# Steps 1 to 5 of a fused encoder layer in an order of their own, and the first feed-forward tile begun in mid step 6

## The chip, the cores and the metric

One Trainium2 chip, all 8 cores, the same program on each with its own data. The time is device microseconds of the slowest core. A core has a matmul engine (TensorE, PE in the profile; PEld is its weight load), VectorE (DVE), ScalarE (ACT), GpSimd (POOL) and SyncE (SP). The last two only issue transfers here.

## The reference

One layer of a hybrid encoder, for a prompt (4 sequences of 8192 frames of 1024 channels) and for 8 short sample sequences of 32 frames with caches:

```
mods = Linear(SiLU(c))                        # shift, scale, gate, twice
h = RMSNorm(x) * (1 + scale1) + shift1
z = h @ w_in                                  # mLSTM q k v o i f, attention q k v
h_m = RMSNorm(mlstm_chunkwise(q, k, v, i, f)) * sigmoid(o)    # 4 heads of 128
attn = band_attention(aq, ak, av, sinks)      # 8 heads of 64, own chunk and 2 before
x = x + gate1 * (concat(h_m, attn) @ w_out)
h2 = RMSNorm(x) * (1 + scale2) + shift2
x = x + gate2 * (relu(h2 @ w_up)**2 @ w_down)
```

The outputs are both results, and for both groups the newest keys and values and the state of the mLSTM.

## The kernel before

Each core has one half of one prompt sequence (4096 frames, `NBLK` = 32 blocks of 128) and one sample sequence. A first stage (up to some 240 us) runs through the half in front for the mLSTM state alone. Then a loop over steps `k` = 0 to 37 does everything else. Step 0 has the sample block, steps 1 to 32 have one prompt block each. Every engine has its own program of the same loop (`tensor_program`, `scalar_program`, `vector_program`), written out by hand: the order in which the helpers are called is the order of the work, and semaphores hold the engines together.

The helpers that matter here, with PE's first. `aq` (line 235, like `vv`, `oo`, `akvg`) projects the attention queries of the block and opens the step. `qk` (line 317) is called for q and for k. `mt(k - 1)` (435) transposes the mixed heads of the block before, ScalarE copies them to `mixT`, and `wo(k - 1, half)` (445) is their output projection in two halves, which VectorE adds to the residual in `x2` (951). `qtr`, `ktr` transpose, `scores` (363) and `lg` (413) are the logits of the two mixers, `state` (399) and `num` (389, 390) belong to the mLSTM, `pv` (425) to the attention, `gates_a`, `gates_b`, `gates_c` (345 to 355) to the running maximum. The first norm of block `k + 2` is `sq1` (ScalarE), `r1` (VectorE), `n1` (PE, 249), `rstd1` (ScalarE), `h1` and `hg` (VectorE). The second norm of block `k - 1` is `sq2`, `r2`, `n2` (255), `rstd2`, `h2` in the same roles. With a tile's fourth block, `h2` also scales and shifts the whole tile of 512 frames, which opens its feed-forward. On VectorE `den`, `mix` and `pvn` normalise the two mixers' results, `kr` and `gates_nf`, `gates_m` serve the next block.

Between these calls stand calls `ffn(k, x)`, with `x` from 1 to 16, that spread a list of feed-forward groups evenly over four steps. The prompt's tile `u` of four blocks has 32 up groups (line 461, 8 matmuls of 128 by 512) and 32 down groups (483) in steps `6 + 4u` to `13 + 4u`, with the next tile's. The list is cut by `ffn_upto`:

```
if 2 <= k <= 5:
    n = 4 * (k - 2) + (x >= 9) + (x >= 11) + (x >= 12) + (x >= 14)
...
u, q = divmod(k - 6, 4)
...
n = len(FL[u]) * (16 * q + x) // 64
```

The sample's feed-forward (lines 470 and 494, 16 groups) fills steps 2 to 5, four in each. It works on slabs of `w_up` and `w_down` that GpSimd's transfers read as f32 and write as bf16 to six slots (`slot_s`: both `fs` buffers, one `h2T` and three parts of `uT`), from which they are also stored to HBM as bf16 (`wup_s`, `wdn_s`; line 1485 loads, 1490 stores). Slab `q` of 6 to 15 is loaded only when the matmuls of slab `q - 6` are through and its store has landed. The prompt's feed-forward reads the bf16 copies through SyncE (line 1577) into the two `fs` buffers; the first such load waits for the store of slab 12, which shares its buffer.

PSUM has eight banks: two (`fring`) for feed-forward groups, six (`ring`, `ring2`) in turn for all else from step 0 on. A call of `claim` waits until the bank's last user is through.

Of the kernel before, what the change touches and what calls it, by code (L numbers as in the profile page):

```python
# [6 lines left out]
F32 = mybir.dt.float32  # L7
BF16 = mybir.dt.bfloat16
AF = mybir.ActivationFunctionType
ALU = mybir.AluOpType  # L10
# [3 lines left out]
KC = 8  # L14
# [15 lines left out]
def build_program(NM, NP):  # L30
# [31 lines left out]
    with es:  # L62
# [115 lines left out]
        def ffn_upto(k, x, pos):  # L178
            if 2 <= k <= 5:
                n = 4 * (k - 2) + (x >= 9) + (x >= 11) + (x >= 12) + (x >= 14)  # L180
                a = pos.get("s", 0)
                pos["s"] = max(a, n)
                return 0, FS[a:n]
            u, q = divmod(k - 6, 4)
            if k < 6 or u >= NMT:
                return u, []
            n = len(FL[u]) * (16 * q + x) // 64
            a = pos.get(u, 0)
            pos[u] = max(a, n)
            return u, FL[u][a:n]  # L190
# [8 lines left out]
        def tensor_program(e):  # L199
# [238 lines left out]
            def wo(k, half):  # L438
                T = Tk(k)
                e.wait_ge(S("a_mt"), k + 1)  # L440
                pb = ring(("wo", k, half), "d_x2", 2 * k + half + 1)
                for cc in range(4):
                    c = 4 * half + cc
                    for kc in range(KC):
                        i = e.matmul(pb[:, cc * 128:cc * 128 + T], lhsT=wout[:, kc, c * 128:(c + 1) * 128], rhs=mixT[:, kc, 0:T], start=(kc == 0), stop=(kc == KC - 1))  # L445
                i.then_inc(S("p_wo"), 1)

            pos = {}
# [95 lines left out]
            ring_state["pool"] = list(range(2, 8))  # L544
            ring_state["at"] = 0

            for k in range(NBLK + 6):
                main = k <= NBLK
                if k == 0:
                    e.wait_ge(S("ld_winb"), 16)  # L550
                if main:
# [7 lines left out]
                    qk(k, C_Q, "q", "a_q", "p_q")  # L559
                ffn(k, 2)  # L560
                if 1 <= k <= NBLK + 1:
                    if k == 1:
                        e.wait_ge(S("d_wout"), 1)
                    wo(k - 1, 0)
                if main:
                    qk(k, C_K, "k", "a_k", "p_k")
                ffn(k, 3)
# [40 lines left out]
        def scalar_program(e):  # L608
# [23 lines left out]
            def sq2(k):  # L632
                T = Tk(k)
                e.wait_ge(S("d_x2"), 2 * k + 2)
                sq_free()
                act(sqf[:, 0:8 * T].rearrange("p (t c) -> p c t", c=KC), x2v(k), AF.Square, "a_sq2")
                last["sq"] = ("d_r2", k + 1)

            def rstd2(k):
# [104 lines left out]
            def mt(k):  # L744
                T = Tk(k)
                e.wait_ge(S("p_mt"), k + 1)
                act(mixT[:, :, 0:T], bank(place[("mt", k)]).bitcast(BF16).rearrange("p (c t) -> p c t", t=128)[:, :, 0:T], AF.Copy, "a_mt")

            def qk(k, key, dst, psem, sem, scale):
                T = Tk(k)  # L750
# [21 lines left out]
            def ex(k, q):  # L772
# [4 lines left out]
                    e.wait_ge(S("p_lg"), 2 * k + kv + 1)  # L777
                if q == 0:
                    e.wait_ge(S("a_krs"), 2 * k + 4)
                sc = 1.0 if k == 0 and ti == 0 else rks[0:Tb, ks, kv:kv + 1]  # L780
                pp = pairs[place[("lg", k, kv)]][0:Tb, :, 256 * ti:256 * ti + 256].rearrange("p b (a t) -> p b a t", t=128)[:, :, :, 0:T]
                act(Pm[q][0:Tb, :].rearrange("p (a b t) -> p b a t", b=2, t=128)[:, :, :, 0:T], pp, AF.Exp, "a_ex", scale=sc)
# [90 lines left out]
            krs(0, 3, TS)  # L873
            kts(2, 3, TS)

            for k in range(NBLK + 6):
                main = k <= NBLK
                end = 1 <= k <= NBLK + 1
                if main:
                    aq_sq(k)  # L880
                    if k > 0:
                        gates_e(k)
# [7 lines left out]
                ffn(k, 2)  # L890
                if main:
                    qk(k, "k", kT, "p_k", "a_k", KSCALE)
                ffn(k, 3)
# [45 lines left out]
        def vector_program(e):  # L939
# [269 lines left out]
            def r2(k):  # L1209
                T = Tk(k)  # L1210
                e.wait_ge(S("a_sq2"), k + 1)
                if k > 0:
                    e.wait_ge(S("d_h2"), k)
                red(rs2[:, 0:T], sqf[:, 0:8 * T].rearrange("p (t c) -> p t c", c=KC), ALU.add, "d_r2")

            def h2(k):
                T = Tk(k)
# [153 lines left out]
            hg(1)  # L1371
            e.wait_ge(S("d_flag"), 3)

            for k in range(NBLK + 6):
                main = k <= NBLK
                end = 1 <= k <= NBLK + 1
                if main:
# [7 lines left out]
                ffn(k, 2)  # L1385
                if end:
                    x2(k - 1, 0)
                ffn(k, 3)
                if end:
                    x2(k - 1, 1)  # L1390
                ffn(k, 4)
# [330 lines left out]
```

## Time and profile before

| what | us |
|---|---|
| median of 3 runs | 1843.7 |
| lowest and highest run | 1842.62, 1846.68 |
| profiled execution, own time | 1838.68 |
| its span, slowest core (core 5) | 1837.1 |
| spans of the eight cores | 1831.2 to 1837.1 |
| PE busy | 1688.6 (92%) |
| VectorE busy | 970.0 (53%) |
| ScalarE busy | 818.0 (45%) |

The span is from the first to the last instruction of a core; the execution's own time has a little around it. A chain of waits goes back from the last instruction and names at each moment what was waited for. Windows give busy time, the granted clock of PE (1.00 is full) and the share of the 16 DMA engines in a stretch. The prediction's times are of core 5, in us from the span's start.

### The profile page before, as it was taken

The page shows a single profiled execution, that of the slowest core. Times are in us where ns is not written, and L with a number is a line of the kernel's source. Part 1 is how long each engine was busy: PE and PEld are TensorE (multiplying, and loading weights), DVE is VectorE, ACT ScalarE, POOL GpSimd, SP SyncE. Part 2 cuts the span into 40 slices and gives each one's busy share as a digit, 9 for nine tenths or more (in the row PEclk, how much of TensorE's full clock was granted, in tenths as well). Part 3 has the DMA queues.
Part 4 walks back from the last instruction along what each step waited for, and adds up shares of the span by engine and source line. Part 5 has one row for each costly group of instructions (what it writes and reads, how often), then busy time and mean ns, then how long its engine had stood idle before and what let it go on. Part 6 is the DMA issues. An engine that isn't in the chain of part 4 may idle for free.

```text
span 1837.1 us, 38422 instructions; the slowest of 8 cores (1831.2 to 1837.1 us)
## 1 busy us (share of the span) xinstructions
PE 1688.6 (92%) x13649; PEld 988.1 (54%) x13649; DVE 970.0 (53%) x2637; ACT 818.0 (45%) x1532; POOL 96.3 (5%) x180
## 2 busy tenths in 40 slices
PE   1689968788999999999999999999999999999997
PEld 0345535665555555555555555555555555555443
DVE  4267566766555465555555555555555555543210
ACT  4568534554543354345434543454345434442210
POOL 2210011110000000000000000000000000000000
PEclk9999987788999999999999999999999999999999
DMA  9899676797223522342234223422342234224543
GB/s 198 198 212 207 144 123 196 145 220 210 104 104 132 170 99 101 132 171 100 100 132 168 102 101 133 167 102 103 128 172 103 104 127 161 93 93 144 186 154 122
DMA packets 49545, 260.09 MB, mean 142 GB/s; under 512 B 5712, under 2 KB 9712, under 8 KB 25680
## 3 DMA queue, kind: packets, MB, share of 16 engines
q1 hardware_dynamic: 25872, 172.79, 27.6%
q0 software_dynamic: 23488, 84.84, 20.1%
q8 instruction: 116, 1.90, 0.4%
q14 instruction: 69, 0.57, 0.1%
HBM read 260.99 MB, written 34.48 MB: 161 GB/s over the span
## 4 chain that ended last, share of the span: by engine, by line
PE 78%; DMA 7%; DVE 5%; ACT 5%; issue 3%; POOL 1%; DVEq 0%; ACTq 0%; POOLq 0%; SPq 0%
PE psp L461 22%; PE psp L483 22%; PE psp L235 13%; PE psp L445 6%; PE psp L317 6%; DMA sb_h2T<-w_ada 2%; DMA wdn_s<-sb_fs 2%; ACT sb_uT L612 2%; DMA wdn_s<-sb_uT 1%; ACT sb_Eo L612 1%; DMA sb_fs<-wup_s 1%; PE psp L435 1%; PE psp L413 1%; DMA sb_xr<-xp 1%; PE psp L425 1%
## 5 line engine op out<-in xcount | busy, mean ns | idle before, releaser
L461 PE MATMUL psp<-sb_h2T,sb_fs 128*128 128x512 bf16 x2048 | 472.9, 379 | 0.9 <-DMA sb_fs<-wup_s 0.9
L483 PE MATMUL psp<-sb_uT,sb_fs 128*128 128x512 bf16 x2048 | 471.4, 379 | 0.0
L483 PEld LDWEIGHTS psp<-sb_uT,sb_fs 128*128 128x128 bf16 x2048 | 193.4, 98 | 205.2 <-issue 2.7
L461 PEld LDWEIGHTS psp<-sb_h2T,sb_fs 128*128 128x128 bf16 x2048 | 192.9, 98 | 205.2 <-issue 4.6
L612 ACT ACTIVATE sb_uT<-psp 128x512 bf16<-128x512 f32 x288 | 172.3, 598 | 240.4 <-PE psp L461 224.2
L951 DVE SCALAR_TENSOR_TENSOR sb_xr<-psp,sb_modT,sb_xr 128x128 f32<-128x128 f32 (+1 forms) x320 | 120.0, 426 | 278.9 <-PE psp L445 154.2
L235 PE MATMUL psp<-sb_win,sb_hT 128*128 128x512 bf16 (+3 forms) x1056 | 235.5, 369 | 7.9 <-ACT sb_PmA L612 7.4
L941 DVE TENSOR_TENSOR sb_uT<-sb_uT 128x512 bf16<-128x512 bf16 x256 | 108.3, 423 | 205.4 <-ACT sb_uT L612 203.8
L235 PEld LDWEIGHTS psp<-sb_win,sb_hT 128*128 128x128 bf16 (+1 forms) x1056 | 105.1, 101 | 115.1 <-issue 21.3
L612 ACT ACTIVATE sb_sq<-sb_xr 128x1024 f32<-128x1024 f32 x48 | 99.0, 2063 | 120.9 <-DVE sb_rs L961 92.8
L445 PEld LDWEIGHTS psp<-sb_PmA,sb_wout 128*128 128x128 bf16 x2112 | 121.2, 98 | 13.2
L317 PE MATMUL psp<-sb_hT,sb_win 128*128 128x128 bf16 (+1 forms) x2112 | 126.9, 218 | 0.7 <-DVE sb_G L941 0.5
L445 PE MATMUL psp<-sb_PmA,sb_wout 128*128 128x128 bf16 (+1 forms) x2112 | 126.7, 218 | 0.0
L235 PE MATMUL psp<-sb_win,sb_uT 128*128 128x512 bf16 (+1 forms) x520 | 125.6, 397 | 0.0
L317 PEld LDWEIGHTS psp<-sb_hT,sb_win 128*128 128x128 bf16 x2112 | 120.1, 98 | 8.4 <-issue 2.0
L612 ACT ACTIVATE sb_Eo<-psp 128x512 f32<-128x512 f32 (+1 forms) x66 | 39.6, 600 | 168.8 <-PE psp L235 168.8
L1533 POOL DMA_DIRECT2D ym<-sb_xr x64 | 34.7, 542 | 1312.1 <-DVE sb_xr L951 1299.8
L612 ACT ACTIVATE sb_PmA<-psp,sb_rks 128x512 bf16<-128x512 f32 (+1 forms) x130 | 86.5, 678 | 18.0 <-PE psp L413 17.9
L961 DVE TENSOR_REDUCE sb_rs<-sb_sq 128x128 f32<-128x1024 f32 (+1 forms) x66 | 78.4, 1188 | 22.7 <-ACT sb_sq L612 22.7
L235 PEld LDWEIGHTS psp<-sb_win,sb_uT 128*128 128x128 bf16 x520 | 51.6, 102 | 60.2 <-issue 10.9
L612 ACT ACTIVATE sb_kT<-psp 128x512 bf16<-128x512 f32 (+1 forms) x33 | 19.4, 588 | 116.7 <-PE psp L317 116.7
L612 ACT ACTIVATE sb_sq<-sb_xb 128x1024 f32<-128x1024 f32 x32 | 66.0, 2064 | 0.0
(214 smaller groups left out, 1755.6 us busy)
## 6 DMA issues: line engine op xcount, KB each, us to landing
sb_fs<-wup_s SPq DMA_DIRECT2D x64, 1024.0 KB, 4.9
sb_fs<-wdn_s SPq DMA_DIRECT2D x64, 1024.0 KB, 5.3
sb_xr<-xp SPq DMA_DIRECT2D x8, 2048.0 KB, 14.5
sb_xb<-xmb SPq DMA_DIRECT2D x32, 512.0 KB, 6.7
ym<-sb_xr POOLq DMA_DIRECT2D x64, 256.0 KB, 4.5
sb_xr<-xm POOLq DMA_DIRECT2D x12, 1024.0 KB, 7.8
sb_fs<-w_ada POOLq DMA_DIRECT2D x24, 256.0 KB, 20.3
sb_h2T<-w_ada POOLq DMA_DIRECT2D x24, 256.0 KB, 20.7
```

The source lines that it names most:

```text
L235: i = e.matmul(pb[0:T, 0:ncols], lhsT=src[:, kc, :], rhs=win[:, kc, c0:c0 + ncols], start=(kc == 0), stop=(kc == KC - 1))
L317: i = e.matmul(pb[:, h * 128:h * 128 + T], lhsT=win[:, kc, c0 + h * 128:c0 + (h + 1) * 128], rhs=hTk(k)[:, kc, :], start=(kc == 0), stop=( ...
L413: i = e.matmul(o, lhsT=kTs[ks][r0:r0 + 64, kv, 0:Tb], rhs=qTs[r0:r0 + 64, 2 * kv:2 * kv + 2, 0:T], start=True, stop=True)
L425: i = e.matmul(pa[0:T, g * 65:(g + 1) * 65], lhsT=Pm[2 * kv + ti][0:Tb, g * 128:g * 128 + T], rhs=vsw[ks][0:Tb, kv, :], start=(ti == 0), s ...
L445: i = e.matmul(pb[:, cc * 128:cc * 128 + T], lhsT=wout[:, kc, c * 128:(c + 1) * 128], rhs=mixT[:, kc, 0:T], start=(kc == 0), stop=(kc == K ...
L461: i = e.matmul(pb, lhsT=fs[q % 2][:, kc, (s % 4) * 128:(s % 4 + 1) * 128], rhs=h2T[u % 2][:, kc, :], start=(kc == 0), stop=(kc == KC - 1))
L483: i = e.matmul(pb, lhsT=w[:, j, :], rhs=uT[:, j, :], start=(j == 0), stop=(j == 31))
L612: i = e.activation(out=out, in_=in_, func=func, **kw)
L941: i = e.tensor_tensor(out=out, in0=a, in1=b, op=op)
L951: i = e.scalar_tensor_tensor(out=out, in0=a, scalar=s, in1=b, op0=op0, op1=op1)
L961: e.tensor_reduce(out=out, in_=a, axis=AX.X, op=op).then_inc(S(sem), 1)
L1533: e.dma_start(out=ym_d[u, c], in_=xr[u % 2][:, c, :]).then_inc(S("st_ya" if c < 4 else "st_yb"), 16)
```

## The change

Steps 1 to 5 get their own order, `early_step(k)`, one for each of PE, ScalarE and VectorE. In it both halves of `wo(k - 1)` stand behind `lg(k)` and ahead of `state(k)`, no longer between the projections. The second norm of block `k - 1` is finished one step later: `sq2(k - 1)` closes ScalarE's step, and `r2`, `n2`, `rstd2`, `h2` follow in the next step as those of block `k - 2`. For it `mixE` and `sqE` are places of their own in `uT` and `PmA`. On VectorE the halves of `x2` go to behind `pm(k, 1)` and behind `chat(k)`, and `hg(k + 2)` to the end. Step 6 keeps the old order, with the second norm of block 4 inserted, and its feed-forward groups 0 to 3 are held back until `ffn(6, 5)`, behind `vv`.

```diff
+        mixE = uT[:, 24:26, :].rearrange("p a b -> p (a b)").rearrange("p (c t) -> p c t", t=128)
+        sqE = PmA[:, :, :].rearrange("p a b -> p (a b)").bitcast(F32)
...
+        early = lambda k: 1 <= k <= 5
+        mix_of = lambda k: mixE if k <= 5 else mixT
+        sq2_of = lambda k: sqE if early(k + 1) else sqf[:, :]
...
-            n = len(FL[u]) * (16 * q + x) // 64
+            n = 0 if k == 6 and x < 5 else len(FL[u]) * (16 * q + x) // 64
...
+            def early_step(k):
+                aq(k)
+                gates_c(k)
+                mt(k - 1)
+                qk(k, C_Q, "q", "a_q", "p_q")
+                qk(k, C_K, "k", "a_k", "p_k")
+                if early(k - 1):
+                    n2(k - 2)
+                vv(k)
+                qtr(k)
+                scores(k)
+                oo(k)
+                ktr(k)
+                n1(ni(k + 2), 128)
+                lg(k)
+                if k == 1:
+                    e.wait_ge(S("d_wout"), 1)
+                wo(k - 1, 0)
+                wo(k - 1, 1)
+                state(k)
+                ffn(k, 9)
+                num(k)
+                ffn(k, 10)
+                akvg(k + 1)
+                ffn(k, 11)
+                pv(k, 0)
+                pv(k, 1)
+                ffn(k, 13)
+                gates_a(k + 1)
+                kt(k + 3, 128)
+                ffn(k, 14)
+                gates_b(k + 1)
+                ffn(k, 16)
...
             def sq2(k):
                 T = Tk(k)
                 e.wait_ge(S("d_x2"), 2 * k + 2)
+                if early(k + 1):
+                    e.wait_ge(S("p_pv"), 2 * (k + 1) + 2)
+                    act(sq2_of(k)[:, 0:8 * T].rearrange("p (t c) -> p c t", c=KC), x2v(k), AF.Square, "a_sq2")
+                    return
...
+            def early_step(k):
...
+                sq1(ni(k + 2), x1v(k + 2), 128)
+                cbf(k)
+                qk(k, "q", qT, "p_q", "a_q", 1.0)
+                qk(k, "k", kT, "p_k", "a_k", KSCALE)
+                if early(k - 1):
+                    rstd2(k - 2)
+                gate_exp(k)
+                kp(k)
+                ex(k, 0)
...
+                kts(k + 3, slot(k + 1), 128)
+                sq2(k - 1)
+                ffn(k, 16)
...
+            def early_step(k):
+                gates_g(k)
+                aq_red(k)
+                aq_norm(k)
+                cr(k)
+                if early(k - 1):
+                    r2(k - 2)
+                r1(ni(k + 2), 128)
+                vprime(k)
+                qts(k)
+                mask(k)
+                if early(k - 1):
+                    h2(k - 2)
+                pm(k, 0)
+                e.wait_ge(S("p_o"), k + 1)
+                h1(ni(k + 2), x1v(k + 2), hTk(k + 2), 128)
+                pm(k, 1)
+                x2(k - 1, 0)
+                pm(k, 2)
+                pm(k, 3)
+                chat(k)
+                x2(k - 1, 1)
+                den(k)
+                ffn(k, 10)
+                gates_z(k + 1)
+                mix(k)
+                kr(k + 1, 128, slot(k + 1))
+                pvn(k)
...
+                gates_nf(k + 1)
+                ffn(k, 12)
+                gates_m(k + 1)
+                ffn(k, 13)
+                hg(k + 2)
+                ffn(k, 16)
```

Two places show how the instructions move. The first is PE in step 3, from the first `qk` on. `sb_hT,sb_win` with 32 matmuls is one `qk`, `sb_PmA,sb_wout` one half of the output projection, `sb_qTs,sb_kTs` the logits, `sb_vx,sb_Kp` is `state`. Before:

```order
L317 MATMUL psp<-sb_hT,sb_win 128x128 x32
L445 MATMUL psp<-sb_PmA,sb_wout 128x128 x32
L317 MATMUL psp<-sb_hT,sb_win 128x128 x32
L445 MATMUL psp<-sb_PmA,sb_wout 128x128 x32
L235 MATMUL psp<-sb_win,sb_hT 128x512 x8
L378 MATMUL psp<-sb_ident_b,sb_qn 128x128 x4
L363 MATMUL psp<-sb_qT,sb_kT 128x128 x4
L235 MATMUL psp<-sb_win,sb_hT 128x512 x8
L370 MATMUL psp<-sb_ident_b,sb_kT 128x128 x4
L249 MATMUL psp<-sb_rs,sb_ones_f 128x128
L413 MATMUL psp<-sb_qTs,sb_kTs 128x256 x8
L399 MATMUL psp<-sb_vx,sb_Kp 128x129 x4
```

The same stretch now:

```order
L322 MATMUL psp<-sb_hT,sb_win 128x128 x64
L260 MATMUL psp<-sb_rs,sb_ones_f 128x128
L240 MATMUL psp<-sb_win,sb_hT 128x512 x8
L383 MATMUL psp<-sb_ident_b,sb_qn 128x128 x4
L368 MATMUL psp<-sb_qT,sb_kT 128x128 x4
L240 MATMUL psp<-sb_win,sb_hT 128x512 x8
L375 MATMUL psp<-sb_ident_b,sb_kT 128x128 x4
L254 MATMUL psp<-sb_rs,sb_ones_f 128x128
L418 MATMUL psp<-sb_qTs,sb_kTs 128x256 x8
L450 MATMUL psp<-sb_uT,sb_wout 128x128 x64
L404 MATMUL psp<-sb_vx,sb_Kp 128x129 x4
```

Both halves of the projection have moved to between the logits and `state`, and the second norm's small matmul (line 260 now) to behind `qk`.

The second place is PE at the start of step 6, from `mt` on; `sb_h2T,sb_fs` is a feed-forward group. Before:

```order
L435 MATMUL psp<-sb_ident_b,sb_mixB 128x128 x4
L461 MATMUL psp<-sb_h2T,sb_fs 128x512 x8
L317 MATMUL psp<-sb_hT,sb_win 128x128 x32
L461 MATMUL psp<-sb_h2T,sb_fs 128x512 x8
L445 MATMUL psp<-sb_PmA,sb_wout 128x128 x32
L317 MATMUL psp<-sb_hT,sb_win 128x128 x32
L461 MATMUL psp<-sb_h2T,sb_fs 128x512 x8
L445 MATMUL psp<-sb_PmA,sb_wout 128x128 x32
L461 MATMUL psp<-sb_h2T,sb_fs 128x512 x8
L235 MATMUL psp<-sb_win,sb_hT 128x512 x8
L461 MATMUL psp<-sb_h2T,sb_fs 128x512 x8
```

Now:

```order
L440 MATMUL psp<-sb_ident_b,sb_mixB 128x128 x4
L322 MATMUL psp<-sb_hT,sb_win 128x128 x32
L450 MATMUL psp<-sb_uT,sb_wout 128x128 x32
L260 MATMUL psp<-sb_rs,sb_ones_f 128x128
L322 MATMUL psp<-sb_hT,sb_win 128x128 x32
L450 MATMUL psp<-sb_uT,sb_wout 128x128 x32
L240 MATMUL psp<-sb_win,sb_hT 128x512 x8
L466 MATMUL psp<-sb_h2T,sb_fs 128x512 x40
```

The first five feed-forward groups stand in one row behind the block's projections.

## Rows read from the trace of the kernel before

**Rows 1.** The page's first line: span and cores.
```profile
span 1837.1 us, 38422 instructions; the slowest of 8 cores (1831.2 to 1837.1 us)
```

**Rows 2.** Chain of waits, 360 to 480 us: start us, us, what.
```profile
396.85 31.05 DMA wdn_s<-sb_fs
...
427.96 12.07 DMA sb_fs<-wup_s
...
440.27 1.89 PE psp L461 x8
...
450.97 1.79 PE psp L445 x32
...
454.49 1.73 PE psp L235 x8
...
473.22 0.90 PE psp L235 x8
```

**Rows 3.** Windows: stretch, busy PE PEld DVE ACT POOL, PEclk, DMA share, GB/s.
```profile
330.00:340.00 10.00, 8.30 (x138) 7.14 (x139) 8.59 (x33) 5.45 (x20) 1.59 (x4) 0.52 0.85 151
360.00:370.00 10.00, 7.85 (x138) 6.96 (x136) 8.41 (x32) 5.73 (x20) 3.17 (x6) 0.50 0.89 217
390.00:400.00 10.00, 7.89 (x146) 7.07 (x142) 8.52 (x29) 5.54 (x17) 2.13 (x4) 0.50 1.00 223
```

**Rows 4.** Windows: step 4, step 6 before its first group, then on.
```profile
370.29:400.89 30.60, 25.38 (x358) 19.92 (x358) 20.62 (x63) 16.06 (x33) 3.19 (x6) 0.78 1.01 220
...
434.66:440.27 5.61, 5.06 (x19) 2.28 (x19) 3.48 (x15) 1.27 (x3) 0.00 (x0) 0.55 1.01 377
440.27:486.60 46.33, 45.52 (x358) 26.70 (x359) 25.45 (x74) 24.46 (x48) 0.00 (x0) 1.00 0.26 96
```

**Rows 5.** Timeline of GpSimd: load of slab 6, store of slab 15.
```profile
329.95 0.54 POOL L1485 DMA_DIRECT2D sb_fs<-w_up  x1 [38.85 <-PE psp L470]
...
424.21 0.53 POOL L1490 DMA_DIRECT2D wdn_s<-sb_uT  x1 [7.97 <-DMA sb_uT<-w_down]
```

**Rows 6.** Timeline of PE: start us, us, operation, [idle before <-releaser].
```profile
279.39 3.50 PE L235 MATMUL psp<-sb_win,sb_hT 128*128 128x512 bf16 x8
...
307.92 3.57 PE L235 MATMUL psp<-sb_win,sb_hT 128*128 128x512 bf16 x8
...
328.37 0.95 PE L470 MATMUL psp<-sb_h2s,sb_fs 128*128 128x32 bf16 x32
...
387.91 0.39 PE L413 MATMUL psp<-sb_qTs,sb_kTs 64*128 64x256 bf16 x4 [1.47 <-ACT sb_Eo L612]
...
394.38 1.92 PE L235 MATMUL psp<-sb_win,sb_hT 128*128 128x264 bf16 x8 [1.04 <-ACT sb_PmA L612]
...
400.89 2.47 PE L235 MATMUL psp<-sb_win,sb_hT 128*128 128x512 bf16 x8
...
434.43 0.37 PE L351 MATMUL psp<-sb_cst,sb_A 128*4 128x128 f32 x1 [2.94 <-DVE sb_A L941]
434.66 3.57 PE L235 MATMUL psp<-sb_win,sb_hT 128*128 128x512 bf16 x8
```

**Rows 7.** Groups of VectorE in steps 3 and 4: busy us, mean ns.
```profile
L961 DVE TENSOR_REDUCE sb_rs<-sb_sq 128x128 f32<-128x1024 f32 x4 | 4.9, 1215 | 2.7 <-ACT sb_sq L612 2.7
L951 DVE SCALAR_TENSOR_TENSOR sb_xr<-psp,sb_modT,sb_xr 128x128 f32<-128x128 f32 x16 | 4.5, 345 | 7.9 <-PE psp L445 7.9
L946 DVE TENSOR_SCALAR sb_hT<-sb_hT,sb_gam,sb_modT 128x128 bf16<-128x128 bf16 x16 | 3.8, 322 | 0.0
...
L941 DVE TENSOR_TENSOR sb_mixB<-psp,sb_st 128x256 bf16<-128x256 f32 x4 | 1.7, 425 | 0.4
```

**Rows 8.** Timeline, step 4: the norm's square, `den`, `mix`.
```profile
385.28 2.06 ACT L612 ACTIVATE sb_sq<-sb_xr 128x1024 f32<-128x1024 f32 x1 [2.94 <-DVE sb_rs L961]
...
392.75 0.15 DVE L956 COPY sb_st<-psp 128x4 f32<-128x4 f32 x1
...
395.50 1.13 DVE L951 SCALAR_TENSOR_TENSOR sb_qn<-psp,sb_st,sb_Eo 128x128 bf16<-128x128 f32 x4 [0.41 <-ACT sb_st L612]
```

More of the change, by code:

```diff
@@ L444, in wo @@
                     for kc in range(KC):
-                        i = e.matmul(pb[:, cc * 128:cc * 128 + T], lhsT=wout[:, kc, c * 128:(c + 1) * 128], rhs=mixT[:, kc, 0:T], start=(kc == 0), stop=(kc == KC - 1))
+                        i = e.matmul(pb[:, cc * 128:cc * 128 + T], lhsT=wout[:, kc, c * 128:(c + 1) * 128], rhs=mix_of(k)[:, kc, 0:T], start=(kc == 0), stop=(kc == KC - 1))
                 i.then_inc(S("p_wo"), 1)
@@ L545, in tensor_program @@
             ring_state["at"] = 0
+            def early_step(k):
[31 more added lines that the diff above has]
+                ffn(k, 16)
             for k in range(NBLK + 6):
                 main = k <= NBLK
+                if early(k):
+                    early_step(k)
+                    continue
                 if k == 0:
@@ L746, in mt @@
                 e.wait_ge(S("p_mt"), k + 1)
-                act(mixT[:, :, 0:T], bank(place[("mt", k)]).bitcast(BF16).rearrange("p (c t) -> p c t", t=128)[:, :, 0:T], AF.Copy, "a_mt")
+                act(mix_of(k)[:, :, 0:T], bank(place[("mt", k)]).bitcast(BF16).rearrange("p (c t) -> p c t", t=128)[:, :, 0:T], AF.Copy, "a_mt")
             def qk(k, key, dst, psem, sem, scale):
@@ L874, in scalar_program @@
             kts(2, 3, TS)
+            def early_step(k):
+                aq_sq(k)
+                gates_e(k)
+                mt(k - 1)
+                aq_rs(k)
+                e.wait_ge(S("ld_xb%d" % (k % 2)), 16 * ((k + 2 + 1) // 2))
+                sq1(ni(k + 2), x1v(k + 2), 128)
[7 more added lines that the diff above has]
+                ex(k, 0)
+                rstd1(ni(k + 2), 128)
+                ex(k, 1)
+                ex(k, 2)
+                ex(k, 3)
+                gate_sig(k)
+                ffn(k, 9)
+                ssq(k)
+                fac(k)
+                ffn(k, 10)
+                e.wait_ge(S("d_gt"), 10 * (k + 1) + 1)
+                gates_ln(k + 1)
+                akv(k + 1, ("akv", k + 1), "p_akv", k + 2, slot(k + 1), 128)
+                ffn(k, 12)
+                krs(k + 1, slot(k + 1), 128)
+                ffn(k, 13)
+                kts(k + 3, slot(k + 1), 128)
+                sq2(k - 1)
+                ffn(k, 16)
             for k in range(NBLK + 6):
@@ L878, in scalar_program @@
                 end = 1 <= k <= NBLK + 1
+                if early(k):
+                    early_step(k)
+                    continue
                 if main:
@@ L890, in scalar_program @@
                 ffn(k, 2)
+                if early(k - 1):
+                    rstd2(k - 2)
                 if main:
@@ L1372, in vector_program @@
             e.wait_ge(S("d_flag"), 3)
+            def early_step(k):
[3 more added lines that the diff above has]
+                cr(k)
+                if early(k - 1):
+                    r2(k - 2)
[3 more added lines that the diff above has]
+                mask(k)
+                if early(k - 1):
+                    h2(k - 2)
[9 more added lines that the diff above has]
+                den(k)
+                ffn(k, 10)
+                gates_z(k + 1)
+                mix(k)
+                kr(k + 1, 128, slot(k + 1))
+                pvn(k)
+                if k == 2:
+                    e.memset(vsw[0][:, :, 64:65], 1.0)
+                gates_nf(k + 1)
+                ffn(k, 12)
+                gates_m(k + 1)
+                ffn(k, 13)
+                hg(k + 2)
+                ffn(k, 16)
             for k in range(NBLK + 6):
@@ L1376, in vector_program @@
                 end = 1 <= k <= NBLK + 1
+                if early(k):
+                    early_step(k)
+                    continue
                 if main:
@@ L1385, in vector_program @@
                 ffn(k, 2)
+                if early(k - 1):
+                    r2(k - 2)
                 if end:
@@ L1388, in vector_program @@
                 ffn(k, 3)
+                if early(k - 1):
+                    h2(k - 2)
                 if end:
```

8 lines of the change are left out of this document (4 added, 4 removed).

## The prediction

> **What bounds the kernel now.** I read the page first for the span, 1837.1 us [rows 1]. The windows by step come next: step 6 takes 46.33 us, with the matmul engine (PE) busy 45.52 at a granted clock of 1.00 [rows 4]. From there on PE alone is the bound, and an order can gain little. Step 4 is another matter: 30.60 us, PE busy 25.38, mean clock 0.78 [rows 4]. By the starts of `aq`, the first matmuls of a step, step 1 took 307.92 - 279.39 = 28.5 us and step 5 took 434.66 - 400.89 = 33.8 [rows 6]. The third view is the chain of waits around step 6 [rows 2]: the first prompt feed-forward matmul starts at 440.27, released by the load of the first bf16 weight slab, and that load hangs on the store of the last slab but three: 31.05 us for the store, then 12.07 us for the load. So this short stretch is bound by transfers, not by PE. The windows [rows 3] show how hard: the DMA share is 0.85, 0.89 and 1.00 in three stretches of 10 us that begin at 330, 360 and 390, and 1.01 from 434.66 to 440.27 [rows 4]. I count that stretch as full.
>
> Two clocks thus run side by side up to 440.27. **The transfers**: the first recycled slab load is issued at 329.95 [rows 5], released by the first sample feed-forward matmul of step 2 at 328.37 [rows 6]; from there the 16 engines need 110.3 us to the first feed-forward (440.27 - 329.95). The last f32 slab has landed at 424.21, when its store goes out [rows 5]; the sixth `aq` starts at 434.66 [rows 6]. **The engines**: `aq` to `aq` the steps as above. PE reached the feed-forward only some 0.6 us before its slab, so both clocks end together.
>
> **The change part by part.**
>
> 1. *The feed-forward begins at mid step 6.* Four projections and `vv` that stood between or behind the first feed-forward groups now stand before them. Their durations: 1.79 us each for four of the kind at 450.97, 1.73 for the kind at 454.49 [rows 2], together 4 x 1.79 + 1.73 = 8.9 us. They run while the slab is still on its way. Everything behind is the same PE work at the same clock: 1837.1 - 440.27 = 1396.8 us from the first group to the end before, 1396.8 - 8.9 = 1387.9 us now. The new end is therefore the new start of the feed-forward plus 1387.9. The five groups in a row cost nothing extra: ScalarE's relu of a group is shorter than PE's 1.73 us for it, and two banks take turns.
>
> 2. *Output projection behind the logits.* Step 4 shows four waits of PE between the second logits and the key projection, the first 1.47, the last 1.04 us [rows 6], 4.2 us in all. They come from ScalarE: the square of the second norm, 2.06 us, sits ahead of the gate's exponential, which frees the bank of the second logits [rows 8]. Now the square goes to the end of the step, and 2 x 1.79 = 3.6 us of projection lie between the logits and `state`. I count these 4.2 us as gone, save 0.5.
>
> 3. *The second norm one step later.* Its reduction (1215 ns [rows 7]), its multiply and its small matmul move to the front half of the next step. No instruction is added or removed. The small matmul is now behind `qk` on PE and waits there for VectorE, which first has to end `hg` (8 x 322 ns [rows 7], some 2 us where they overlap), the gate values, `aq_red`, `aq_norm`, `cr` and then the reduction. Worked from the step's `aq`: gates at 3.3, `aq_norm` ready at 6.2 behind ScalarE, 0.7 for `cr`, 1.2 for the reduction, so 8.1, where PE stands ready at 1.7 + 0.4 + 0.5 + 3.6 = 6.2. This is a new PE wait of up to 2 us; queued behind it is all of `vv`, `qtr`, `scores`. In step 5 the multiply came with the scaling of the whole first tile and held the gates back: PE waited 2.94 us for them before 434.43 [rows 6]. That wait leaves step 5; in step 6 the scaling ends some 11 us behind `aq`, ahead of `vv`'s end.
>
> 4. *The tail.* The second half of `x2` (4 x 345 ns [rows 7]) now stands ahead of `den` on VectorE. From the logits on, VectorE has `mask` until 13, `h2` 1.2, the first `pm`, `h1` 1.2, `pm`, the first `x2` half 1.1, two `pm` of 0.42, `chat` 0.7, the second `x2` half 1.1, and ends it at 20.6. From the first copy of `den` to `mix` step 4 takes 395.50 - 392.75 = 2.75 us [rows 8], which brings 23.3; then `mix` 1.1 [rows 8], `kr` 0.3, `pvn` 1.9 (twice a multiply of 425 ns [rows 7] behind two short ones), the gate sums 0.4: 27.0, and behind the transpose on PE the next `aq` at about 27.5. PE's own work at full clock is 25.4 us less some 3.6 that the half clock now adds (`akvg` 1.92 [rows 6] against 0.90 at 473.22 [rows 2], `aq` 2.47 against 1.73 and so on), about 22, so VectorE's chain, not PE, makes the step. PE waits in the tail some 3.5 us instead of 2.
>
> 5. *The clock.* Each early step has a stretch at a granted 0.50, 360 to 370 and 390 to 400 [rows 3], after the waits of item 2, and it lasts into the next `aq`. With waits in the tail instead, I expect it to stay and to lie later, on `aq` and the first projection; part of that hides behind item 3's wait. I put 1 us on the step for it: 28.5 us against 30.6, so 2 us gained a step. Bounds: 26 us (no half clock, tail chain 1.5 us shorter) and 33 us (every term against it).
>
> *Sum.* Step 1 has no second norm to serve, 26.5 us against 28.5: 2 us. In step 2 the first sample matmul stood 20.45 us behind `aq` (328.37 - 307.92 [rows 6]); now it has ahead of it `aq` at half clock 3.5, gates and transposes 1.5, `qk` 3.8, the wait for the second norm 0.9, `vv` 1.7, `qtr` and `scores` 0.4, `oo` 1.7, transposes and logits 1.4, the projections 3.6, in all 18.5: 2 us again. The first recycled load thus goes out 4 us earlier. Since the engines of DMA are full behind it, the rest of the staging moves by just that: first slab at 440.3 - 4 = 436.3. The other clock: the last f32 slab lands at 424.2 - 4 = 420.2, which now is later than the shortened steps want it (three steps 2 us shorter each want it near 420 as well), 1.5 us to the next `aq`, and 3.5 + 0.6 + 1.0 + 4 x 1.9 + 1.8 = 14.5 us from there to the end of `vv`: 436.2. Both say 436.3, so the span is 436.3 + 1387.9 = 1824.2, **13 us less**. The profiled execution took 1838.68 us, 1.6 more than its span, and lies 5.0 below the median 1843.7 of the runs. I take the 13 us off the median: 1830.7 us. What steps 3 to 5 gain beyond the transfers' 4 us is not paid out: it becomes waits for slabs 13 to 15.
>
> **The rivals.**
>
> *Looser transfers.* The windows with shares of 0.85 and 0.89 [rows 3] have 2.6 us of room, which closer steps would fill. If steps 1 and 2 gain 3 to 3.5 us each (26 us steps, no half clock), the first load goes 6.7 us earlier and the slab is there at 440.3 - 6.7 - 2.6 = 431. Gain 9.3 + 8.9 = 18, median 1825.5. For it speaks that PE's work is only 22 us; against it item 4's chain. Chance 0.17.
>
> *The clock takes the gain.* PE stays at half clock from the tail through `aq` and the projections, 10 us of dense work instead of thin work. Half of that, 5 us, goes on each step, less what item 3 hides: steps stay at 30.6, the first load does not move. The slab is there at 440.3 as before, and of the 8.9 us those 5 us are lost again when the first groups run at half clock behind a wait: gain 4 to 8, median 1836 to 1840. For it: `aq` took 3.5 us in step 1 and PE had a clock of 0.55 from 434.66 to 440.27 [rows 4, 6]. Against it: the full clock was back at once at 440.27. Chance 0.14. The Trainium skill (Perfetto Trace Analysis, Matmul Optimizations) says that the matmul engine scales its power by utilization and should get its work back to back in batches; by it the two projections in one batch would raise the clock in the middle and the thinned tail would lower it, and the granted 0.50 above, in the thin half of the step alone, agrees.
>
> *Slower: VectorE's tail chain.* If the second `x2` ahead of `den` and `hg` behind the gates push the next step's gate values and reduction late each time, VectorE (20.6 of 30.6 us busy [rows 4], with dependent waits between) sets a step of 33 us. Five steps give 5 x 2.4 = 12 us later, the 8.9 us come off: 3 us slower, median 1847. It decides from steps of about 32.3 us on. Against it: the same instructions are there, and what is serial in item 4 ends at 27.5. Chance 0.08.
>
> *It does not do what it says*, a bank of PSUM or a buffer makes the projections wait after all. Worked through by the code, the ring of six banks gives the first projection the bank of the key transposes, which ScalarE's copy frees a few tenths after the logits; the others wait for nothing late. The 8.9 us alone would then stand against a later start: within 3 us of before. Chance 0.08.
>
> **How the numbers follow.** The forecast of 9 to 17 us gain has 0.53, the looser transfers 0.17, the clock 0.14 (a third of it within 0.2%), no effect 0.08, slower 0.08. A change of 0.2%, 3.7 us, is about what a measurement of this kernel can tell from none. Faster by more than that: 0.53 + 0.17 + 0.10 + a little of no effect = 0.82; same 0.09; slower 0.09. The range takes in the looser transfers' end (steps 1 and 2 shorter by 2 us more each: gain 22, 1821.5) and the clock's (gain 4: 1839.5).
>
> **What would show it.** The first feed-forward group at 436 (433 to 438), behind `vv`, with less than 3 us of wait. `aq` to `aq` 28 to 29 us in steps 3 and 4 on PE. Waits of PE before `state` and `num` gone, one before the moved small matmul of up to 2 us and some 3.5 us around the gates. The first recycled load at 326. DMA share 1.00 from there to 436. From the first group to the end 1388 us; if that is 1393 or more, the burst or the clock costs what I counted as nothing. Steps of 32 us or a first load later than 330 make the forecast wrong; a first group before 431 makes it too small.

## The result and the profile after

| | before | changed |
|---|---|---|
| median of the runs made side by side, us | 1846.68 | 1830.85 |
| lowest and highest | 1842.62, 2056.09 | 1828.32, 1895.63 |
| ratio, 95% interval | | 0.9912 (0.9894 to 0.9930) |
| profiled execution, own time | 1838.68 | 1830.05 |
| mean of the eight spans in it | 1834.1 | 1824.0 |

Disturbed runs, up to 1895 and 2056 us, are not in the ratio but stand in the medians; the means of the others, 3 before and 4 changed, are 1844.3 and 1830.0 us. The change saves 0.88% by the ratio, 16 us; by these few means it is 14 us, and by the later measurement after_again 18 us. The forecast was 13 us and 1830.7 us. The rows below are of core 4, whose span is the longest; those of before are of core 5. The page's first line answers to [rows 1]:

```profile
span 1828.5 us, 38427 instructions; the slowest of 8 cores (1819.9 to 1828.5 us)
```

The chain of waits, start, us and what, answers to [rows 2]:

```profile
324.57 10.53 DMA sb_fs<-w_up
335.14 0.52 issue
335.67 25.61 DMA wup_s<-sb_fs
...
362.32 34.07 DMA wdn_s<-sb_uT
...
397.97 28.97 DMA wdn_s<-sb_fs
427.00 12.41 DMA sb_fs<-wup_s
439.42 0.24 issue
439.66 10.45 PE psp L466 x40
```

The reader is to see that it is the same chain: recycled load, three stores, bf16 load, feed-forward. It begins at 324.57 in place of 329.95 [rows 5], but on this core one store took 34.07 us. The first group still comes at 439.66, and the five groups in a row take 10.45 us.

PE's timeline on the same core, start, us, operation, idle before and its releaser, answers to [rows 6]:

```profile
277.81 3.62 PE L240 MATMUL psp<-sb_win,sb_hT 128*128 128x512 bf16 x8
...
304.89 3.57 PE L240 MATMUL psp<-sb_win,sb_hT 128*128 128x512 bf16 x8
...
322.99 0.95 PE L475 MATMUL psp<-sb_h2s,sb_fs 128*128 128x32 bf16 x32
...
360.37 2.88 PE L240 MATMUL psp<-sb_win,sb_hT 128*128 128x512 bf16 x8
...
369.07 0.46 PE L260 MATMUL psp<-sb_rs,sb_ones_f 128*128 128x128 f32 x2 [0.80 <-DVE sb_rs L1048]
...
374.81 3.73 PE L450 MATMUL psp<-sb_uT,sb_wout 128*128 128x128 bf16 x64
378.38 0.40 PE L404 MATMUL psp<-sb_vx,sb_Kp 128*128 128x129 bf16 x4
...
389.37 1.01 PE L499 MATMUL psp<-sb_uTs,sb_uT 128*128 128x32 bf16 x32 [4.08 <-issue]
...
390.39 3.62 PE L240 MATMUL psp<-sb_win,sb_hT 128*128 128x512 bf16 x8
...
415.26 0.99 PE L499 MATMUL psp<-sb_uTs,sb_h2T 128*128 128x32 bf16 x32 [2.14 <-DMA sb_h2T<-w_down]
...
423.07 1.02 PE L499 MATMUL psp<-sb_uTs,sb_uT 128*128 128x32 bf16 x32 [5.97 <-DMA sb_uT<-w_down]
...
424.09 2.82 PE L240 MATMUL psp<-sb_win,sb_hT 128*128 128x512 bf16 x8
...
435.71 1.89 PE L240 MATMUL psp<-sb_win,sb_hT 128*128 128x512 bf16 x8
439.66 10.45 PE L466 MATMUL psp<-sb_h2T,sb_fs 128*128 128x512 bf16 x40 [2.06 <-DMA sb_fs<-wup_s]
```

`state` (L404) now follows the projections with no wait. The moved small matmul (L260) waits 0.80 us. One wait of 4.08 us stands in the tail, and step 5 (424.09 - 390.39 = 33.7 us) holds 2.14 + 5.97 us of waits for slabs 14 and 15. Windows with the columns of [rows 3, 4]: step 3, step 4, `aq` of step 5, its middle, step 6 before its first group, and the first 3.3 us of the burst in two pieces.

```profile
331.85:360.37 28.52, 24.68 (x358) 18.85 (x358) 20.65 (x63) 16.71 (x38) 2.65 (x5) 0.91 1.01 185
360.37:390.39 30.02, 23.83 (x361) 18.56 (x358) 20.68 (x63) 16.17 (x35) 3.17 (x6) 0.91 1.00 188
...
390.39:394.00 3.61, 3.61 (x10) 1.09 (x8) 2.63 (x13) 0.00 (x0) 0.00 (x0) 0.50 0.95 260
400.00:412.00 12.00, 11.82 (x170) 9.12 (x170) 9.12 (x22) 6.20 (x14) 0.54 (x1) 1.00 1.01 225
...
424.09:439.66 15.57, 13.07 (x157) 9.89 (x156) 13.69 (x40) 6.23 (x11) 0.00 (x0) 0.94 0.96 287
...
439.66:441.60 1.94, 1.94 (x5) 0.69 (x6) 0.36 (x1) 0.00 (x0) 0.00 (x0) 0.50 0.41 171
441.60:443.00 1.40, 1.40 (x4) 0.44 (x3) 0.00 (x0) 0.00 (x0) 0.00 (x0) 0.50 0.15 61
```

Step 4 has a mean clock of 0.91, against 0.78 before. The half clock is left on `aq`; the dense middle runs at 1.00. The projections in one batch (3.73 us at 374.81, for twice 1.79) belong to that stretch. The Trainium skill (Perfetto Trace Analysis, Matmul Optimizations) says that the engine scales its power by utilization and wants matmuls back to back in batches; with 1.00 in the batch and 0.50 on the `aq` behind a 4.08 us wait, the trace agrees.

### The profile page after: what moved, and what is told of

Read it like the earlier page. It is cut to its first block, busy times and chain, and to the rows that moved or that the text cites. A ratio compares the mean times of both kernels' runs of the same rounds, so it can differ in the third digit from the quotient of the medians.

```text
span 1828.5 us, 38427 instructions; the slowest of 8 cores (1819.9 to 1828.5 us)
## 1 busy us (share of the span) xinstructions
PE 1678.6 (92%) x13649; PEld 980.8 (54%) x13649; DVE 969.2 (53%) x2637; ACT 814.8 (45%) x1532; POOL 96.2 (5%) x180
## 4 chain that ended last, share of the span: by engine, by line
PE 77%; DMA 9%; ACT 5%; DVE 5%; issue 3%; POOL 1%; DVEq 0%; ACTq 0%; POOLq 0%; SPq 0%
PE psp L466 23%; PE psp L488 22%; PE psp L240 13%; PE psp L322 6%; PE psp L450 5%; DMA sb_h2T<-w_ada 2%; DMA wdn_s<-sb_uT 2%; ACT sb_uT L654 2%; DMA wdn_s<-sb_fs 2%; DMA wup_s<-sb_fs 1%; ACT sb_Eo L654 1%; PE psp L440 1%; PE psp L418 1%; PE psp L430 1%; DVE sb_h2T L1033 1%
## 5 line engine op out<-in xcount | busy, mean ns | idle before, releaser
L654 ACT ACTIVATE sb_uT<-psp 128x512 bf16<-128x512 f32 (+1 forms) x294 | 177.5, 604 | 244.7 <-PE psp L466 228.9
L654 ACT ACTIVATE sb_sq<-sb_xr 128x1024 f32<-128x1024 f32 x44 | 90.8, 2064 | 103.7 <-DVE sb_rs L1048 76.8
L450 PEld LDWEIGHTS psp<-sb_PmA,sb_wout 128*128 128x128 bf16 x1728 | 101.0, 98 | 12.7
L450 PE MATMUL psp<-sb_PmA,sb_wout 128*128 128x128 bf16 x1728 | 105.3, 219 | 0.0
L654 ACT ACTIVATE sb_PmA<-psp,sb_rks 128x512 bf16<-128x512 f32 (+1 forms) x130 | 85.4, 675 | 18.4 <-PE psp L418 18.2
L1048 DVE TENSOR_REDUCE sb_rs<-sb_sq 128x128 f32<-128x1024 f32 (+1 forms) x61 | 73.2, 1200 | 18.5 <-ACT sb_sq L654 18.5
```

The costliest lines, as they stand in the source:

```text
L654: i = e.activation(out=out, in_=in_, func=func, **kw)
L1048: e.tensor_reduce(out=out, in_=a, axis=AX.X, op=op).then_inc(S(sem), 1)
```

## The experiments

One core says little here, since slabs land some us apart from core to core. The table has means over the eight cores of each profiled execution, read in each core's trace: when GpSimd issues the first recycled load, when the store of slab 15 goes out (slab 15 has landed), when PE starts the first prompt feed-forward group, and from there to the core's last instruction. The ratio is to the kernel before on the same chip. The last column is the mean core's span over the timed executions.

| kernel | first recycled load | slab 15 in | first group | first group to end | ratio (95%) | timed mean core |
|---|---|---|---|---|---|---|
| before, trace of the prediction | 328.2 | 422.3 | 438.2 | 1395.9 | | |
| before_again | 327.4 | 422.9 | 438.4 | 1398.7 | 1.0009 (0.9994 to 1.0024) | 1839.5 |
| changed | 324.2 | 419.2 | 434.7 | 1389.3 | 0.9912 (0.9894 to 0.9930) | 1823.5 |
| after_again | 323.7 | 418.9 | 434.0 | 1388.3 | 0.9907 (0.9887 to 0.9927) | 1822.4 |
| delay_only | 330.2 | 425.4 | 448.6 | 1388.2 | 0.9967 (0.9954 to 0.9980) | 1835.9 |
| early4 | 322.0 | 418.0 | 432.3 | 1400.1 | 0.9958 (0.9941 to 0.9975) | 1832.9 |
| half_before | 329.6 | 406.3 | 439.0 | 1397.9 | 0.9972 (0.9960 to 0.9983) | 1836.1 |
| half_after | 324.4 | 395.7 | 430.0 | 1389.7 | 0.9877 (0.9860 to 0.9895) | 1818.7 |
| late_dns | 322.6 | 417.4 | 432.9 | 1389.4 | 0.9904 (0.9885 to 0.9924) | 1822.8 |
| slots | 325.3 | 426.7 | 441.4 | 1388.0 | 0.9932 (0.9908 to 0.9956) | 1828.3 |
| slots_late | 321.7 | 423.5 | 431.1 | 1388.5 | 0.9881 (0.9862 to 0.9901) | 1819.8 |
| slots_late2 | 323.6 | 424.1 | 432.2 | 1388.7 | 0.9902 (0.9887 to 0.9918) | 1821.5 |
| norm_only | 325.3 | 420.9 | 436.1 | 1390.1 | 0.9919 (0.9900 to 0.9937) | 1825.6 |
| wo_only | 324.8 | 420.8 | 439.0 | 1388.6 | 0.9927 (0.9908 to 0.9946) | 1826.9 |

**The theory**: two clocks end together before the first group, the transfers' (110 us from the first recycled load) and the engines' (five steps), and the change moves both by about 4 us and takes 8.9 us of work from behind them. **The rival**: one of the parts, or one clock, makes the whole gain.

**delay_only**, the kernel before with the late feed-forward alone:

```diff
-            n = len(FL[u]) * (16 * q + x) // 64
+            n = 0 if k == 6 and x < 5 else len(FL[u]) * (16 * q + x) // 64
```

> The old order of steps 1 to 5, with only the first feed-forward groups held back to mid step 6. Theory A (two clocks, both end together before): the transfers end at 440 as before, but PE now stands at the end of step 6's projections only at 434.7 + 14.5 = 449, so the first group starts near 448 and the 8.9 us are only moved: within 2 us of the kernel before. Rival C (the held-back groups are the gain by themselves, steps count for nothing): 8 us faster than before.

By the profile it is worth nothing: the first group 10.4 us later than in the two traces of before (448.6 to 438.2), 7.7 to 10.5 less behind it. PE works through the projections, and its own clock then sets the start. The timed gain is 0.33% all the same, 3.6 us in the mean core, more than the 2 us that the theory allows. Part of it can be waits for slabs that the trace of the prediction lacks: before_again has 3.65 and 3.57 us ahead of the first group on cores 1 and 4, and behind them 1399.5 and 1400.3 us to the end; that trace had 1.24 us at most, and 1396 behind it. But in the mean over the cores the wait ahead of the group is 1.4 us in before_again and 0.4 in that trace, so it covers only part of the 3.6. The rest is not shown.

PE's timeline, core 4 of delay_only, has no wait for the slab:

```profile
448.62 1.67 PE L235 MATMUL psp<-sb_win,sb_hT 128*128 128x512 bf16 x7
450.13 8.80 PE L461 MATMUL psp<-sb_h2T,sb_fs 128*128 128x512 bf16 x40
```

**early4**, the new order for steps 1 to 4 alone, with the old one in step 5 and without the late feed-forward:

```diff
-        early = lambda k: 1 <= k <= 5
+        early = lambda k: 1 <= k <= 4
...
-            n = 0 if k == 6 and x < 5 else len(FL[u]) * (16 * q + x) // 64
+            n = len(FL[u]) * (16 * q + x) // 64
```

> The new order in steps 1 to 4 only, step 5 and the start of the feed-forward as before. Theory A: the first slab load goes out 4 us earlier as in the full change and the bf16 slab is there near 436, which the first group (ahead of step 6's projections) starts at; nothing covers the transfers: 4 us faster than before, 8 to 9 slower than the full change. Rival B (PE's order in steps 1 to 5 pays by itself, transfers are no bound): four steps 3.5 us shorter, 12 to 14 us faster than before, about equal to the full change.

This order moves the whole staging: 322.0 + 110.3 = 432.3. But PE is there long before its slab and has nothing in hand. PE's timeline, core 4:

```profile
424.50 0.39 PE L440 MATMUL psp<-sb_ident_b,sb_mixB 128*128 128x128 bf16 x4
433.45 3.57 PE L466 MATMUL psp<-sb_h2T,sb_fs 128*128 128x512 bf16 x8 [8.56 <-DMA sb_fs<-wup_s]
```

The group behind that wait takes 3.57 us instead of 1.89, and the rest is 1400.1, 4.2 and 1.4 us longer than in the two traces of before. So the order of steps 1 to 4 gives 6.6 us in the timed mean core (1839.5 - 1832.9), the late groups alone 3.6, all together 16.0: the parts need each other. The order brings the slab earlier, and the late groups give PE something to do until it comes. The new order of step 5 without the late groups was not run; with PE waiting 5.8 to 8.6 us for the slab on every core of early4, a shorter step 5 would have lengthened that wait.

**half_before** and **half_after** load the left half only of slabs 6 to 15 (the other half keeps old weights), in the two kernels; stores stay whole:

```diff
+                if q >= 6:
+                    e.dma_start(out=slab_s(q)[:, 0:4, :], in_=src[:, 0:4, :]).then_inc(S("ld_sl%d" % (q % 6)), 16)
+                    return
```

> The kernel before with half of every recycled f32 slab left out (slabs 6 to 15 load 4 of 8 chunks; the second halves of these weights are stale). 10.5 MB of source bytes less. Theory A: the transfers' clock ends some 25 us earlier, the engines' clock stays: the first group starts 0 to 1 us earlier, 0 to 1 us faster than before. Rival (transfers alone are the bound before): 15 us or more faster.

> The changed kernel with the same halves left out. Theory A: only the engines' clock is left, steps of 25 to 28 us without slab waits: step 6 starts near 413, first group near 427 against 434.7 in the mean over the cores, 7 us faster than the changed kernel, 17 to 20 faster than before. Rival B (transfers are no bound): same as the changed kernel within 1 us.

With slabs in early, no core of either run waits for one up to the first group, and what is left is the engines' clock. From the first step's `aq` to the first group it runs 161.0 us in half_before, as in before (161.1): there the transfers hid exactly. In half_after it is 151.6 against 156.0 in the changed kernel, so the engines' clock went down by 9.4 us, although 8.9 us more of PE's work now stands ahead of the group. Steps 2 to 5 last 27.0, 27.8, 28.8 and 28.0 us without the slab waits (core 0). In time half_after saves a further 4.8 us (1823.5 - 1818.7), about those 4.4, where 7 was expected: step 4 did not get shorter than 28.7 us on any core, and the first group stands at 430.0, not 427. Half_before gains 0.28%, 3.4 us in the mean core, where 0 to 1 was expected. Its waits ahead of the first group are gone, and before_again had 1.4 us of them in the mean; the rest is as open as delay_only's.

**before_again** and **after_again** are the two kernels unchanged.

> The kernel before once more, unchanged, for a second trace beside its timed runs. The half-load kernel and the delay-only kernel were 0.28 and 0.33% faster than it, 3 to 4 us in the mean of the cores' spans, where two clocks that end together leave 0 to 2. If the transfers usually end some 4 us later than in the trace that was shown first, this trace shows a wait of 3 to 5 us for the bf16 slab ahead of the first feed-forward group on most cores and a mean core span near 1839. If the shown trace was typical, waits of 0 to 1 us and 1834, and the two gains need another cause.

> The changed kernel once more, unchanged, for a direct comparison with the next: 0.991 of the kernel before, as first measured.

The kernel before repeats within 0.1%, the changed one within 0.05% in its ratio. The wait of 3 to 5 us that before_again was to show on most cores stands on two of the eight, and its mean span is 1837.1 us, between the two expected values. The second profile of the changed kernel has a mean span of 1822.3 us and 1388.3 behind the first group.

**late_dns** holds the last two sample groups back to ahead of the first prompt group:

```diff
+                n = min(n, 14)
...
+            if k == 6 and a == 0 and n > 0:
+                return u, FS[14:16] + FL[u][a:n]
```

> The changed kernel with the last two sample feed-forward matmul groups (slabs 14 and 15) moved out of step 5 to just ahead of the first prompt group in step 6. Step 5 no longer waits for slabs: 28 to 29 us instead of 31. But the first group still waits for the bf16 slab, 110 us behind the first recycled load: theory A: 0 to 1 us faster than the changed kernel. If engines alone counted: 3 to 4 us faster.

Step 5 falls to 26.9 to 28.2 us, and PE then waits 1.9 to 5.9 us for the bf16 slab on seven of the cores. 110.3 us from load to group, as before: the wait for slabs 14 and 15 only moves. Its interval overlaps with the changed kernel's: no difference shown.

**slots** gives the staging other buffers (the waits and the order of the first loads follow, beyond the lines shown), so that the `fs` buffers are free earlier and the first bf16 loads go out 14 to 26 us earlier; **slots_late** and **slots_late2**, one kernel on two chips, are slots and late_dns together:

```diff
-        slot_s = [fs[0][:, :, :], fs[1][:, :, :], h2T[1][:, :, :]] + [uT[:, 8 * i:8 * i + 8, :] for i in range(3)]
+        slot_s = [uT[:, 0:8, :], h2T[1][:, :, :], uT[:, 8:16, :], uT[:, 16:24, :], fs[0][:, :, :], fs[1][:, :, :]]
```

> The changed kernel with the six slots in another order: the two buffers of the prompt's slabs hold slabs 4, 10 and 5, 11, so that the first bf16 slab load waits for the store of slab 10 instead of 12 (slabs 12 to 15 lie in uT and h2T, whose first users wait for their stores). Theory A: the wait ahead of the first group is gone, but step 5 still waits for slabs 14 and 15: 0 to 1 us faster than the changed kernel.

> Both together. Theory A: neither clock of the transfers holds PE: first group 151.7 us behind step 1's start plus 1.7 us for the two moved groups, as in the half-load kernel (151.65) against 156.0 in the changed kernel: 3 to 4 us faster than the changed kernel. If the transfers' capacity binds elsewhere (the relu into uT waits for a store): no gain.

> The kernel with the slots in another order and the last two sample groups in step 6, once more, beside the changed kernel on the same chip: 3 to 4 us faster than it, 0.988 to 0.989 of the kernel before. If the first difference (0.9881 against 0.9912, measured in two calls) was chance, the two agree within 1 us.

The two rows are of slots, core 4: SyncE's first bf16 loads, and PE's wait for slab 15.

```profile
402.20 13.79 SPq L1709 DMA_DIRECT2D sb_fs<-wup_s  x2
```

```profile
427.39 1.02 PE L499 MATMUL psp<-sb_uTs,sb_uT 128*128 128x32 bf16 x32 [10.19 <-DMA sb_uT<-w_down]
```

In the changed kernel those loads go out at 427.00 and PE waits 5.97 for that slab. The wait for the first group is gone, but the loads now run beside the last staging loads, which land 7.5 us later (426.7 against 419.2), and the kernel is 4.8 us slower than the changed one in the mean core, where 0 to 1 us faster was expected. The intervals overlap, and only two timed executions stand behind it (mean cores 1827.1 and 1829.5, against 1822.9 to 1824.0); the profile's later slab 15 is the firmer sign. It was a bad idea that the full DMA share of [rows 3, 4] could have told. The Trainium skill (DMA: Bandwidth & Descriptors, Issuing engines are not separate DMA queues) says that transfers of all issuing engines run on the same 16 and interleave; the 10.19 us agree. Together with late_dns the first group is back at 431.1 us (431.1 and 432.2 in the two runs), and slots_late measured 0.9881. The second time, beside after_again, it had 0.9902 to 0.9907: 1 us in the medians (1828.11 and 1829.14), inside both intervals. A version better than the changed kernel is not shown.

**norm_only** keeps the two halves of the projection between the others as before, and moves the second norm; **wo_only** moves the projection and finishes the norm in its own step, at the step's end and not at its old place. Both have the late groups. The lines shown are of PE's program.

```diff
                 qk(k, C_Q, "q", "a_q", "p_q")
...
+                wo(k - 1, 0)
                 qk(k, C_K, "k", "a_k", "p_k")
...
                     n2(k - 2)
+                wo(k - 1, 1)
                 vv(k)
...
-                wo(k - 1, 0)
-                wo(k - 1, 1)
                 state(k)
```

```diff
-                if early(k - 1):
-                    n2(k - 2)
                 vv(k)
...
                 gates_b(k + 1)
+                n2(k - 1)
```

> The changed kernel with both halves of the projection, and their adds on VectorE, back between the projections of q and k and ahead of v in steps 1 to 5; the second norm stays one step later. Theory (ScalarE's square was what held the logits' bank): most of the step's gain is the norm's, 1.5 us wait before the second logits gone, but with nothing between logits and state PE waits there again for the exponentials: steps 2 to 4 of 28.5 to 30 us against 27 to 28.5, 2 to 5 us slower than the changed kernel. Rival (the projections' place is the gain): steps of 30.5 us as before, 8 us slower.

> The changed kernel with the second norm finished in its own step again, all of it at the step's end (square behind the value copies, reduction behind the gate sums, small matmul last, multiply ahead of hg); the projections stay behind the logits. Theory: its 2.06 us square and 1.2 us reduction now lie in the tail chain that makes the step: 29 to 31 us a step, 6 to 10 us slower than the changed kernel. Rival (the projections' place is the gain): within 2 us of it.

Each alone brings step 2 to 28.1 to 28.6 us; before it was 31.6, both together have 27.0. In the timed mean core, beside after_again (1822.4), norm_only is 3.2 us slower, as expected, and wo_only 4.5, where 6 to 10 was expected. Both intervals overlap with that of after_again. With the norm's square and reduction at the step's end, step 2 of wo_only is 1.5 us longer than the changed kernel's and step 3 (27.8 us in the mean, 28.1 in the changed kernel) no longer at all, so they do not simply add to a chain that makes the step. What is missing in norm_only stands in PE's timeline, core 2, ahead of `state` in step 4, where the projections no longer cover ScalarE:

```profile
380.99 0.39 PE L404 MATMUL psp<-sb_vx,sb_Kp 128*128 128x129 bf16 x4 [0.84 <-ACT sb_rs L654]
```

In wo_only (core 2) VectorE's timeline shows the scaling of the tile, then `hg`, then the gates; and PE's shows who pays:

```profile
420.68 2.67 DVE L1021 TENSOR_SCALAR sb_h2T<-sb_h2T,sb_gam,sb_modT 128x512 bf16<-128x512 bf16 x8
423.26 1.87 DVE L1021 TENSOR_SCALAR sb_hT<-sb_hT,sb_gam,sb_modT 128x128 bf16<-128x128 bf16 x8
...
425.46 0.17 DVE L1016 TENSOR_TENSOR sb_G<-sb_A,psp 128x12 f32<-128x12 f32 x1
```

```profile
427.11 1.95 PE L450 MATMUL psp<-sb_uT,sb_wout 128*128 128x128 bf16 x32 [2.59 <-ACT sb_uT L651]
...
434.19 8.80 PE L466 MATMUL psp<-sb_h2T,sb_fs 128*128 128x512 bf16 x40
```

ScalarE takes the copy of the mixed heads behind the gates' exponential, so PE's projection waits 2.59 us in step 6. There the engines' clock is the later one: the first group comes 114.2 us behind the first recycled load, not 110, with no wait for its slab. From slab 15 to the first group wo_only has 18.2 us, the changed kernel 15.4 and 15.1. Against this place of the norm, the move is thus worth most in step 6, by taking the tile's scaling out of the gates' way.

## Why the prediction was right, and where its numbers missed

*The two clocks*: shown. From the first recycled load to the landing of slab 15 are 94.1 and 95.5 us in the two traces of before, 95.1 and 95.2 in those of the changed kernel, 96.0 in early4 and 94.8 in late_dns, with steps of quite different length. The forecast "the rest of the staging moves by just that" held. From that load to the first group are 110.0 us in the first trace of before (111.0 in before_again), 110.5 in the changed kernel, 110.3 in early4, late_dns and after_again. Before, this is the engines' time as much as the transfers': half_before has 109.5 with no slab wait. In the changed kernel it is the transfers': half_after has 105.6. The load went out 4.0 us earlier in the mean (forecast 4), the first group came 3.5 earlier (forecast 4); on core 5, for which 326 was given, the load has 324.63. The 4.0 hides two differences, and that it fits so well is partly luck: counted from the `aq` of step 1, the load came 5.6 us earlier (51.1 to 45.5), as step 1 gained 3.4 and the first part of step 2 gained 2.2 where 2 and 2 were given, but that `aq` itself stood 1.6 us later in the changed trace, as it varies from run to run (276.3 to 279.3).

*Item 1, the 8.9 us*: right in mechanism. On six cores the rest is 1387.2 to 1388.8 us (forecast 1387.9). Two claims in it missed. "The five groups in a row cost nothing extra" missed on one core of eight: on core 4, behind 2.06 us of wait, they took 10.45 us with a granted clock of 0.50 at first; on the others, four of which waited up to 1.35 us, they took 8.79. And in this one profile cores 3 and 6 lost 4 to 6 us in the last tile, the largest piece on core 3 a wait for a bf16 slab:

```profile
1708.79 11.55 PE L466 MATMUL psp<-sb_h2T,sb_fs 128*128 128x512 bf16 x41 [3.85 <-DMA sb_fs<-wup_s]
```

after_again has no such core (1387.0 to 1390.0), and the kernel before has the same wait in its second trace, before_again, on cores 0 (the row) and 5:

```profile
1724.76 43.29 PE L461 MATMUL psp<-sb_h2T,sb_fs 128*128 128x512 bf16 x192 [3.94 <-DMA sb_fs<-wup_s]
```

So it belongs to the execution, not to the change; what delays a slab there was not traced. It takes about 1.2 us from the 10.1 us by which the mean span fell. The "46.33 us" given to step 6 ran past its end (`aq` of step 7 stands at 483.87, 43.6 us behind the first group); the sum didn't use it.

*Items 2 and 3*: right. The waits around `state` are gone; the new wait ahead of the small matmul is 0.80 us where "up to 2" was given. The value of item 3 was named (the scaling no longer holds the gates back) but not priced by itself; wo_only prices it at 4.5 us in the mean core, some 3 of them in step 6.

*Items 4 and 5*: close in size. From `aq` to the first sample matmul step 2 takes 18.1 us (forecast 18.5). Without slab waits the steps are 27.0 to 28.8 us (forecast 28.5); step 2 gained 4.7 us (31.6 to 26.9), not 2. That VectorE's chain makes the step was not shown, and step 3 of wo_only speaks against it. The tail's wait is 4.08 us where 3.5 was given. The half clock stayed on `aq` as forecast.

*The other clock*: the transfers do hold back what the steps gain, 8.1 us of waits for slabs in step 5 of core 4, as the last sentence of the sum said. Half_after puts a number on it: 4.8 us. The "other clock" of the sum, 420.2 + 1.5 + 14.5, starts from the landing of slab 15, so it is the transfers once more (15.4 us measured for 16.0) and no second proof; by its own clock PE would have been there 4.4 us earlier.

*The rivals*. Looser transfers: its premise nearly came true, steps 1 and 2 last 26.0 and 26.9 us in the mean, but the windows' room was not to be had: from the load to slab 15 it was 94 to 96 us before and after. The clock: real on cores that wait (1.65 us in the burst), not the 5 us given. The slower rival needs steps of 32.3 us; only step 5 is that long, by its slabs. The size: 14 to 18 us timed against 13 by one profile. The 1830.7 us given and the 1830.85 measured agree better than the working does: the median that the 13 us were taken from, 1843.7, is 3.0 us below the 1846.68 of the side-by-side runs. That trace was of a favourable execution, 5 to 8 us below the medians, with little waiting for slabs. The timed gains of delay_only (0.33%) and half_before (0.28%), which that trace prices at about nothing, would fit with longer waits in typical executions, but before_again shows only part of such waits ahead of the first group. Why typical executions take longer stays open.

## What to carry to other kernels

Where a chain of transfers and a chain of engine steps end at the same place, shortening one alone is paid out only in part. Time both from their common start, and bring the work that doesn't need the transfer in front of the wait. A profile of one execution on the fast side of the timed ones can lack waits that such a change fills; the gain here was 1 to 5 us larger than the sum from it.

## What the runs showed of the hardware

A store of 1024 KB that lands while the 16 engines are full (share 1.00 from 335.67 to 427.00) takes 25.61, 34.07 and 28.97 us in one chain; a bf16 load of the same size takes 12.41 us at 427.00 and 5.0 (median of 47) from 600 to 1600 us. The row is of the view of transfers, core 4, 600 to 1600 us:

```profile
sb_fs<-wup_s SPq DMA_DIRECT2D x47, 1024.0 KB, 5.0
```

And the granted clock: a wait of 2.06 us for a slab ahead of 439.66 was followed by 0.50 for the first 3.3 us of the burst, after 12.7 us at 1.00, and the burst of five groups took 10.45 us. Behind waits of 1.42 us (norm_only), 1.57 (after_again) and 1.90 (late_dns, core 6) it took 8.79 us, at the full clock. But the length of the wait alone does not decide: in late_dns core 2 lost clock behind 2.23 us (0.50 in the first 2 us of its burst), and core 5 did not behind 2.81:

```profile
432.54 8.79 PE L469 MATMUL psp<-sb_h2T,sb_fs 128*128 128x512 bf16 x40 [2.81 <-DMA sb_fs<-wup_s]
```
